# A two-block transformer kernel on one core: the third mixer's score tiles dealt out anew, and two kinds of product begun with their upper part

**Trace summary.** How to read it: one execution, slowest core, us unless ns; L and a number is a source line. 1 busy time by engine, 2 the same in 40 slices (tenths; PEclk the granted TensorE clock), 3 DMA queues, 4 the chain that set the end, 5 groups by cost and what they waited for, 6 DMA issues and landing times. The chain is left out here.

```text
span 1745.1 us, 36494 instructions
## 1 busy us (share of the span) xinstructions
PE 1712.1 (98%) x14039; PEld 1670.9 (96%) x14039; DVE 1411.9 (81%) x1915; ACT 910.0 (52%) x1276; POOL 433.3 (25%) x685
## 2 busy tenths in 40 slices
PE   7999999999999999999999999999999999999998
PEld 6999999999999999989999999989999998799998
DVE  6877898788779978898987798669988896788555
ACT  3433367764335533365633457566444567764444
POOL 6322311013223222321222225440222232401000
PEclk9999999999999999999999999999999999999999
DMA  9997857549987788867699855235888772257550
GB/s 341 360 354 270 302 179 266 171 150 327 307 305 245 264 293 290 297 224 257 225 326 305 289 196 193 97 122 167 304 296 292 230 201 79 76 203 242 181 179 24
DMA packets 261793, 411.45 MB, mean 236 GB/s; under 512 B 21950, under 2 KB 204414, under 8 KB 261560
## 3 DMA queue, kind: packets, MB, share of 16 engines
q1 hardware_dynamic: 224968, 290.67, 50.5%
q0 software_dynamic: 36720, 119.36, 19.4%
HBM read 408.90 MB, written 2.63 MB: 236 GB/s over the span
## 5 line engine op out<-in xcount | busy, mean ns | idle before, releaser
L2863 DVE TENSOR_TENSOR lo<-raw,hi 128x2048 fp32r<-128x2048 f32 (+1 forms) x256 | 576.8, 2256 | 161.9 <-ACT hi L2691 161.1
L2691 ACT CAST hi<-raw 128x2048 fp32r<-128x2048 f32 (+2 forms) x266 | 497.3, 1872 | 374.8 <-PE dacc L2381 188.5
L2379 PE MATMUL up<-operand_hi,hi 128*128 128x256 f32 x1952 | 553.0, 283 | 1.4 <-DVE lo L2863 1.4
L2380 PE MATMUL up<-operand_lo,hi 128*128 128x256 f32 x1952 | 552.3, 283 | 0.0
L2381 PE MATMUL up<-operand_hi,lo 128*128 128x256 f32 x1952 | 552.2, 283 | 0.0
L2156 POOL DMA_DIRECT2D ada<-in_ada_w_dram x448 | 267.4, 613 | 845.8 <-DVE ada_acc L2899 797.6
L2379 PEld LDWEIGHTS up<-operand_hi,hi 128*128 128x128 f32 x1952 | 374.5, 192 | 2.2 <-DVE lo L2863 2.0
L2380 PEld LDWEIGHTS up<-operand_lo,hi 128*128 128x128 f32 x1952 | 374.5, 192 | 0.0
L2381 PEld LDWEIGHTS up<-operand_hi,lo 128*128 128x128 f32 x1952 | 374.5, 192 | 0.0
L2899 DVE SCALAR_TENSOR_TENSOR ada_acc<-ada,c_col,ada_acc 128x512 f32<-128x512 f32 x420 | 315.1, 750 | 13.6 <-DMA ada<-in_ada_w_dram 0.3
L2379 PE MATMUL dacc<-act_hi,hi 128*128 128x256 f32 x1072 | 303.5, 283 | 2.6 <-DVE act_lo L3075 2.6
(11 more groups left out here) (471 smaller groups left out, 2735.8 us busy)
## 6 DMA issues: line engine op xcount, KB each, us to landing
ada<-in_ada_w_dram POOLq DMA_DIRECT2D x448, 256.0 KB, 4.8
raw<-in_ffn_wg_dram SPq DMA_DIRECT2D x88, 512.0 KB, 5.4
raw<-in_ffn_wu_dram SPq DMA_DIRECT2D x88, 512.0 KB, 5.1
raw<-in_ffn_wd_dram SPq DMA_DIRECT2D x88, 512.0 KB, 5.5
raw<-in_ffn_w_up_dram SPq DMA_DIRECT2D x88, 512.0 KB, 4.5
raw<-in_ffn_w_down_dram SPq DMA_DIRECT2D x46, 512.0 KB, 4.5
raw<-in_hg_w_in_dram SPq DMA_DIRECT2D x32, 512.0 KB, 4.9
raw<-in_attn_w_qkv_dram SPq DMA_DIRECT2D x24, 512.0 KB, 7.6
```

Of the source, the lines that this page charges most:

```text
L2379: pe.matmul(o, stat[0], mov[0], start=start, stop=False, skip_group_check=True)
L2380: pe.matmul(o, stat[0], mov[1], start=False, stop=False, skip_group_check=True)
L2691: last = act.copy(put(slab(hi, s, SPL)), take(slab(raw, s, RAW)))
L2863: last = dve.tensor_tensor(put(slab(lo, s, SPL)), take(slab(raw, s, RAW)), put(slab(hi, s, SPL)).bitcast(F32), ALU.subtract)
```

**Starting point.**

| | us |
|---|---|
| median of 3 runs (1745.63 to 1747.50) | 1746.71 |
| the profiled execution | 1746.72 |
| its span | 1745.1 |
| PE busy (98% of the span) | 1712.1 |
| DVE busy (81%) | 1411.9 |
| ACT busy (52%) | 910.0 |
| POOL busy (25%) | 433.3 |
| PE waiting for POOL at the narrow levels, 4 times | 5.5 |
| mean bandwidth of the DMA | 236 GB/s |

**Task.**

```python
def spatial_gating(h, w_in, ln_g, ln_b, w_s, b_s, w_out):
    z = gelu(h @ w_in)
    u, v = split(z, 2)
    v = layer_norm(v, ln_g, ln_b)                      # the affine: * ln_g, + ln_b
    mixed = einsum('gts,bnsgc->bntgc', w_s * causal, v) + b_s
    return (u * mixed) @ w_out                         # the gate, then the output product

def hgrn2_mixer(h, w_in, w_out, g_norm, lb):           # the third mixer
    q, f_pre, i_in, g = split(h @ w_in, ...)
    log_f = log(lb + (1 - lb) * sigmoid(f_pre)); k = (1 - lb) * sigmoid(-f_pre)
    # per chunk: b = cumsum(log_f), decay = exp(b_t - b_s) for s <= t
    # scores = sum_k q_t k_s decay ; o = scores @ v + state part
    o = rmsnorm(o, g_norm) * silu(g)
    return o @ w_out

def conv_ffn(h, w_up, conv_w, conv_b, w_down):
    a, v = split(h @ w_up, 2)
    return (silu(causal_conv3(a) + conv_b) * v) @ w_down
```

**Patch.** Four parts.

1. **Attention:** ACT's two small exponentials go behind `root(1)`, and the six VectorE operations that use them behind `maxima(1)`.
2. **Gating:** the second row product (m = 1) waits for the slab's `hi` alone and runs hi with hi, hi with the operand's lower part, and only then lo (`low_last`). The affine is done by halves of 512 columns, and `mix` waits for the half it needs. The first output product runs through the operand's upper part first (`down_late`), and needs the lower part only for its last third.
3. **Third mixer:** in `TILE_ENDS` three bounds go up by one (10 to 11, 17 to 18, 22 to 23), so tiles 10, 17 and 22 come one half earlier. In ACT's loop the cast of slab b+m+2 goes ahead of the exponentials behind the second half of the product before, and `result(1)`, `result(2)` go behind them.
4. **Feed-forward:** the first down product of every feed-forward stage is a `down_late`: it waits for the upper part of the activation, runs 32 of its 48 products with it, and then waits for the lower part. In the `raw_first` stages VectorE's split of slab b+4 is cut in two halves, with `first_product` between them.

The diff, cut to its core:

```diff
@@ attention, ACT
-            act.wait_ge(S["lam_done"], 1)
-            act.activation(lam_s[:, 2:4], lam_s[:, 0:2], ACT.Exp).then_inc(S["lam_exp"], 1)
-            act.wait_ge(S["lam_done"], 2)
-            act.activation(lb_tmp[:, 0:16], lb_tmp[:, 0:16], ACT.Exp).then_inc(S["lam_exp"], 1)
             root(0)
...
             root(1)
+            act.wait_ge(S["lam_done"], 1)
+            act.activation(lam_s[:, 2:4], lam_s[:, 0:2], ACT.Exp).then_inc(S["lam_exp"], 1)
+            act.wait_ge(S["lam_done"], 2)
+            act.activation(lb_tmp[:, 0:16], lb_tmp[:, 0:16], ACT.Exp).then_inc(S["lam_exp"], 1)
             exps(0)
@@ attention, VectorE
             split_lo(b + 5)
-            dve.wait_ge(S["lam_exp"], 2)
...
             recip(0)
...
             maxima(1)
+            dve.wait_ge(S["lam_exp"], 2)
...
             combine(0)
@@ pe_gating
             for m in range(4):
-                slab_ready(b + 2 + m)
+                if m == 1:
+                    pe.wait_ge(hi_done, b + 2 + m + 1)
+                else:
+                    slab_ready(b + 2 + m)
                 row_product(b + 2 + m, operand_stat(m), m == 0, m == 3, normed_count("G") - KB + 2 * m + 2,
-                            first_of="G" if m == 0 else None)
+                            first_of="G" if m == 0 else None, low_last=m == 1)
...
-            pe.wait_ge(S["ln_done"], 2)
             pe.wait_ge(S["ws_done"], 1)
             for c in range(4):
+                pe.wait_ge(S["ln_done"], 2 + c // 2 * 2)
...
             for m in range(4):
                 slab_ready(b + 8 + m)
+                if m == 0:
+                    pe.wait_ge(S["gated_hi"], 1)
+                    down_late(b + 8, operand_mov(0), lambda: pe.wait_ge(S["operand_ready"], 4 * OPND["Go"] + 1))
+                    continue
                 pe.wait_ge(S["operand_ready"], 4 * OPND["Go"] + m + 1)
-                down_product(b + 8 + m, operand_mov(m), m == 0, m == 3)
+                down_product(b + 8 + m, operand_mov(m), False, m == 3)
@@ dve_gating
-            affine(0)
-            affine(1)
+            for h in range(2):
+                affine(0, h)
+                affine(1, h)
             split_lo_half(b + 8, 1)
@@ third mixer
-        TILE_ENDS = (0, 1, 3, 5, 8, 10, 13, 15, 17, 20, 22, 25, 28)
+        TILE_ENDS = (0, 1, 3, 5, 8, 11, 13, 15, 18, 20, 23, 25, 28)
@@ third mixer, ACT's loop
-                if m == 14:
-                    result(2)
                 split_hi(b + m + 2)
+                if m > 9:
+                    exps_behind(m - 1, 1)
+                if m >= 13:
+                    result(m - 12)
                 exps_behind(m, 0)
                 if m == 11:
                     result(0)
-                if m < 14:
-                    exps_behind(m, 1)
-                if m == 12:
-                    result(1)
@@ new: a down product through the operand's upper part first
+            def down_late(s, mov, low_ready):
+                sl = (slab(hi, s, SPL), slab(lo, s, SPL))
+                for low in range(2):
+                    if low:
+                        low_ready()
+                    for j, kk in itertools.product(range(KB), range(2)):
+                        o = kk * D + j * P
+                        for n, t in enumerate(sl[0:2 - low]):
+                            last = pe.matmul(dacc[:, j * SEQ:(j + 1) * SEQ], t[:, o:o + P], mov(low, kk),
+                                             start=(low == 0 and n == 0 and j % 2 == 0 and kk == 0), stop=False,
+                                             skip_group_check=True)
+                last.then_inc(slab_used, 1)
@@ row_product
+                passes = ((0, (0,)), (1, (0,)), (0, (1,))) if low_last else ((0, (0, 1)), (1, (0,)))
+                for n, (part, parts) in enumerate(passes):
+                    if n == 2:
+                        slab_ready(s)
+                    elif normed is not None:
                         pe.wait_ge(S[("norm_hi", "norm_lo")[part]], normed)
...
@@ ffn, down
+                    if start:
+                        pe.wait_ge(S["acthi_done"], count_up(p, 0) + 1)
+                        down_late(s, act_mov(0), lambda: pe.wait_ge(S["actlo_done"], count_up(p, 0) + 1))
+                        return
...
@@ VectorE, raw_first stages
-                    split_lo(b + 4)
+                    split_lo_half(b + 4, 0)
                     first_product()
+                    split_lo_half(b + 4, 1)
```

More of the change, by code:

```diff
@@ L893, in dve_attention @@
             split_lo(b + 5)
-            dve.wait_ge(S["lam_exp"], 2)
-            link(dve.tensor_tensor(neg_lam, lam_s[:, 3:4], lam_s[:, 2:3], ALU.subtract))
-            link(dve.tensor_scalar(neg_lam, neg_lam, -LAMBDA_INIT, None, ALU.add))
-            link(dve.tensor_tensor(lb_tmp[:, 16:24], lb_tmp[:, 0:8], lb_tmp[:, 8:16], ALU.add))
-            link(dve.reciprocal(lb_tmp[:, 16:24], lb_tmp[:, 16:24]))
-            link(dve.tensor_tensor(lb_col, lb_tmp[:, 0:8], lb_tmp[:, 16:24], ALU.mult))
-            link(dve.tensor_scalar(oml_col, lb_col, -1.0, 1.0, ALU.mult, ALU.add))
             recip(0)
@@ L913, in dve_attention @@
             maxima(1)
+            dve.wait_ge(S["lam_exp"], 2)
+            link(dve.tensor_tensor(neg_lam, lam_s[:, 3:4], lam_s[:, 2:3], ALU.subtract))
+            link(dve.tensor_scalar(neg_lam, neg_lam, -LAMBDA_INIT, None, ALU.add))
+            link(dve.tensor_tensor(lb_tmp[:, 16:24], lb_tmp[:, 0:8], lb_tmp[:, 8:16], ALU.add))
+            link(dve.reciprocal(lb_tmp[:, 16:24], lb_tmp[:, 16:24]))
+            link(dve.tensor_tensor(lb_col, lb_tmp[:, 0:8], lb_tmp[:, 16:24], ALU.mult))
+            link(dve.tensor_scalar(oml_col, lb_col, -1.0, 1.0, ALU.mult, ALU.add))
             combine(0)
@@ L969, in pe_gating @@
         def pe_gating(pe, slab_ready, col_product, row_product, down_product, operand_stat, operand_mov, ada_sum, token_product,
-                    gain_sum, raw_products, keep_warm):
+                    gain_sum, raw_products, keep_warm, down_late):
             b = BASE["G"]
@@ L1074, in statistics, with affine @@
                     ins.then_inc(S["ln_stats"], 1)
-            def affine(t):
-                v = vg_sb[:, t * D:(t + 1) * D]
+            def affine(t, h):
+                o = slice(h * 512, (h + 1) * 512)
+                v = vg_sb[:, t * D + h * 512:t * D + (h + 1) * 512]
                 dve.wait_ge(S["ln_sqrt"], 2 + t)
-                link(dve.tensor_tensor(v, v, ln_g_row, ALU.mult))
-                dve.tensor_tensor(v, v, ln_b_row, ALU.add).then_inc(S["ln_done"], 1)
+                link(dve.tensor_tensor(v, v, ln_g_row[:, o], ALU.mult))
+                dve.tensor_tensor(v, v, ln_b_row[:, o], ALU.add).then_inc(S["ln_done"], 1)
             def gate(c):
@@ L2473, in token_product, with row_product @@
                 last.then_inc(slab_used, 1)
-            def row_product(s, stat, start, stop, normed=None, first_of=None):
+            def row_product(s, stat, start, stop, normed=None, first_of=None, low_last=False):
                 sl = (slab(hi, s, SPL), slab(lo, s, SPL))
-                for part, parts in ((0, (0, 1)), (1, (0,))):
-                    if normed is not None:
+                passes = ((0, (0,)), (1, (0,)), (0, (1,))) if low_last else ((0, (0, 1)), (1, (0,)))
[3 more added lines that the diff above has]
+                    elif normed is not None:
                         pe.wait_ge(S[("norm_hi", "norm_lo")[part]], normed)
                     for t, kk in itertools.product(range(NT), range(2)):
-                        if first_of is not None and part == 0 and kk == 0:
+                        if first_of is not None and n == 0 and kk == 0:
                             pe.wait_ge(S[("gate_scaled", "up_scaled")[t]], raw_first.index(first_of) + 1)
@@ L2489, in row_product @@
                                                  start=(start and kk == 0 and part == 0 and q == 0),
-                                                 stop=(stop and kk == 1 and part == 1), skip_group_check=True)
+                                                 stop=(stop and kk == 1 and n == len(passes) - 1), skip_group_check=True)
                 last.then_inc(slab_used, 1)
```

4 lines of the change are left out of this document (2 added, 2 removed).

**Estimate beforehand.** The prediction took TensorE (PE), busy 98% of the span, as the bound, with gains only from its waits and lower-clock time. 1.2 + 1.45 + 0.65 + 5.4 + 2.2 = 10.9 off 1746.7 gave 1735.8 us, range 1733.3 to 1741.0.

**Outcome.**

| | before | after |
|---|---|---|
| median, us (5 runs each) | 1746.56 (1745.63 to 1747.50) | 1737.63 (1735.32 to 1738.39) |
| the profiled execution | 1746.72 | 1735.71 |
| its span | 1745.1 | 1734.1 |
| PE busy | 1712.1 | 1708.0 |
| PE standing (span less busy) | 33.0 | 26.1 |

The account below looks back on a forecast made before the run.

Parts of the forecast that it names:

- Gating (a): Gating, second row product: starts on its slab's upper part and needs the lower only after 16 of 24 products; 1.45 us.
- Gating (b) and (c): Gating: half affines start the mixing 0.74 us earlier; first output product waits for ScalarE's cast alone; together 0.65 us.
- (d): Third mixer: tile 22 a half ahead, paid while waiting some 1.8 us for tile 20's bank; 0.3 us gained.
- (e): Third mixer: casts moved ahead of the exponentials cost nothing, except perhaps at tile 13 (level 15); bound 0 to 0.6 us.
- (a): Third mixer: tile 10 a half ahead brings tile 12's 64-wide level 1.0 us earlier, a wait of some 0.9 left.
- Step (c): Third mixer: tile 17 ahead, tile 19's level ready because ScalarE's 1.90 us cast now runs before its exponentials; 2.6 us.
- step (b): Third mixer: with only 0.9 us of wait left at tile 12, the first fall of the clock goes; 1.5 us.
- (1): Rival: third mixer's stops only change places, clock falls return and level 15 is late; 1739.4 to 1741.5 us; chance 0.20.
- (2): Rival: third mixer gives more, the waits of 0.9 and 0.84 us go; down to 1733.5 us; chance 0.06.
- (3): Rival: early passes don't help in convolution stages or first output product, another input being last; 1738.6 us; chance 0.10.
- (4): Rival: third mixer's exponentials starve behind the casts, five slabs cost 12.5 us; 1753.7 us; chance 0.04.

Follow-up runs that it names:

- the part alone: Part 2 (gating) alone added to the kernel before: 1744.27 us median of 10 runs, ratio 0.9995.
- the second trace: The changed kernel measured once more with no edit: 1737.45 us median of 4 runs, ratio 0.9951; its traced execution took 1737.57 us.

**Why the prediction was right, and where it was not.**

**What bounds the kernel.** Right. All that was gained is waits of PE and time at the lower clock; products cost what they did, in the new order too (0.12 us apart at L2479).

**Attention: right.** 1.2 forecast, 1.30 to 1.34 measured. The reciprocal ends at 260.92, forecast 261.07, behind VectorE's split, as the step said. The six moved operations cost nothing.

**Gating (a): right**, 1.45 against 1.59 to 1.62.

**Gating (b) and (c): the sum was near, the account wrong.** Forecast 0.65, measured 1.03 to 1.05. The mixing did start 0.74 us earlier, to the hundredth. But the run with whole affines reaches the first output product at the same time: the halves give nothing, and it is (c), the wait for the cast alone, that gives all. The forecast also charged each half affine 0.72 us; a pair took 1.33 (797.25 to 798.58 in the timeline of the changed kernel), as an instruction that doesn't need the one before starts 0.1 us before its end. So the cast ended 0.5 us earlier than forecast, and the wait was 0.73 instead of 1.0.

**The step that failed: behind the gating mixer nothing was looked for.** The prediction let the lead run on from the first output product. The stretch behind it stood in the sum at nothing, without a reason. Runs with the part alone and with VectorE's tiles moved show that VectorE, not PE, sets when F3 begins: 1.2 to 1.3 us are given back wherever the tiles stand in their old place (1.8 where a fall of the clock followed). The prediction even noted that the halves cost VectorE 0.85 us there, and didn't ask who is late next. VectorE's list in the kernel before has no pause over 0.2 us from the affines at 800.17 to the fourth residual update at 833.79.

**Third mixer: right in size and in its waits.** Forecast 5.4, measured 5.28 to 5.30. The waits at tiles 12, 19, 22 and 26 were forecast as 0.9, none, 1.8 and 0.9 and came as 0.85, none, 1.82 and 0.77; (d) was 0.3 and measured 0.30; level 15 was in time, so (e) cost nothing. Read at the same products in the second trace, (a) gave 1.04 up to tile 12's level, (b) 1.49 behind it and (c) 2.61 up to tile 19's. Behind that, the second fall that went gave 1.4 and the wait that came cost 1.7, so they nearly cancel, as (d) said; 0.14 at tile 5 nobody had forecast.

Two reasons in it were wrong though. Step (c) said that tile 19 is ready because the cast runs ahead of its exponentials; the table alone does it, and the casts add 0.2 us. And step (b) gave a condition for the falls of the clock, a wait of 2 us or more with little but narrow tiles between. The falls did go with the new table, in all traces that have it. But they also went in the run with the old table and the moved casts, where PE stood 0.69 and 1.97 us at tile 12. The old list with the old table has both falls in all three of its traces, the other eleven traces none. But the falls aren't fixed parts of the old list either: of the 25 executions of the kernel before that were measured beside the parts alone, four have a mean clock of 0.999, at 1743.7 to 1744.6 us. The trace of before, with three falls, has 0.997, and one fall takes 0.001 off (3.41 x 0.5 of 1745 us), so those four had about one in all, and each lacked at least one of the mixer's two. What the new table gains by the clock is thus not the same against every execution. What exactly keeps the clock up isn't settled by these runs; that a fall costs 1.5 us is (the products behind it in the run with the moved casts, and the fall in the sparse attention).

**The rule on the shared ports.** The prediction set it against the change, with a wait of 0.9 us at tile 12 as its price. That holds. The split that starts at 1112.22 stands until POOL's product ends at 1112.89 and then takes its 2.28, to 1115.1; POOL's next product, begun at 1113.21, ends 0.6 later, at 1115.64. So the rows fit, to 0.15 us, two engines that exclude each other for whole instructions. The Trainium skill (SBUF — State Buffer, Who interferes with whom) says so of a VectorE instruction with two SBUF inputs and a GpSimd one that reads SBUF.

**First down products: right**, 2.2 forecast, 2.12 to 2.15 measured.

**The rest of the way to 1737.6.** The stages of the second trace give 10.2 us, 0.7 below the forecast's sum: 1.27 for F3's start, less 0.6 that gating gave over its forecast. The spans of that trace and the one of before give 9.2: the fall at the kernel's last products, which the trace of before has not, takes the other 1.0. The ratio of the runs says 9.3 (7.2 to 11.2); which falls the executions without a trace had isn't known, so that the median lies so near the second trace is in part luck. The rivals: (1) has not come in the traces, (2) holds nowhere, (3) fails for both products, (4) neither. The lower end of (2), 1733.5, doesn't follow from the prediction's own bound of 7.1 for the mixer, which gives 1734.1.

**What to carry to other kernels.**

When a part makes the busiest engine earlier, follow the other engines' lists to the next point where they meet, also where the profile shows no wait there now: an engine without pauses is a bound that a late PE hides. Look at where a split and another engine's product overlap before moving either; one split moved behind the emptying of a bank was worth 1.6 us. A stage's gain of a microsecond is read from traces at the same instruction, since whole executions differ by two.

**What was not expected of the hardware.**

The collision of VectorE and POOL costs both. A half split, 1.22 us alone, took 1.77 and 1.86 beside POOL's products, and POOL's product, 0.72 alone, took 1.37 beside a half split and 2.43 beside a whole one. So cutting an instruction in two frees POOL sooner, while VectorE still pays for each meeting.

Falls of the granted clock to 0.50 come at some places in some executions only: in the sparse attention in eight of fourteen traces, at the kernel's last products in eight, near 40 us in seven. Most last 3.4 us, two in the sparse attention 6.8, and they cost up to 1.5 for each 3.4. The executions of one kernel differ by 2 to 5 us, more than most parts of this change are worth, and the falls are a good part of it: of the 25 executions above, the four with a mean clock of 0.999 took 1743.7 to 1744.6 us and the two with 0.995 took 1747.6 and 1748.0. They aren't all of it: with the moved casts alone six of eight executions show 0.999 and differ by 2.8 us.
